# Routed-expert rows inside a hybrid layer: one tile's top-k choice moved into the next projections, and one ring of row buffers kept through the closing loop

### What does this kernel compute?

```python
def peer(xn, w_pq, sub_keys, expert_u, expert_v):
    q = (xn @ w_pq).reshape(B, L, PEER_HEADS, 2, PEER_HALF)
    s = jnp.einsum('blhpc,hpkc->blhpk', q, sub_keys)        # 2 x 128 scores per head
    sv, si = lax.top_k(s, PEER_TOPK)                        # best 16 of each half
    cand = (sv[..., 0, :, None] + sv[..., 1, None, :]).reshape(B, L, PEER_HEADS, 256)
    cv, ci = lax.top_k(cand, PEER_TOPK)                     # best 16 of the pair sums
    i1 = jnp.take_along_axis(si[..., 0, :], ci // PEER_TOPK, axis=-1)
    i2 = jnp.take_along_axis(si[..., 1, :], ci % PEER_TOPK, axis=-1)
    experts, gates = i1 * N_KEYS + i2, jax.nn.softmax(cv, axis=-1)
    ...
    h = jnp.einsum('ped,pd->pe', expert_u[experts], xn)
    return jnp.einsum('pe,ped->pd', jax.nn.gelu(h) * gates, expert_v[experts])
```

### What does the change do?

The block `choose` of part one goes away. Its steps are dealt out between the twelve convolution chunks of part two's projections, which carry 64 rows (before 34 there and 32 in the block), two before and two after each choice step. The scores of that tile wait in the still unused half of `y`. The list of pair sums has 80 entries per head (those that can hold the best 16) and no longer 256, in all choices, with more small index operations to decode a place in it. The closing loop uses the nine ring buffers and seven more, GpSimd issues its first nine rows at the end of the last `choose`, before the barrier, and `AHEAD` is 5 instead of 2. The rows that VectorE sums itself begin after part two's projections.

```diff
--- before.py
+++ after.py
@@ -53,7 +53,10 @@
 DRING, RING, SMALL, PAIR = 4, 9, 12, 2
-AHEAD = 2
+AHEAD = 5
+GROUPS = 5
@@ -146,7 +149,7 @@
         self.acc, self.out, self.uv = acc, out, dram["expert_uv"]
-        self.ring = t.sb("ring", [P, RING, 2 * D])
+        self.ring = whole.sb("ring", [P, RING, 2 * D])
         self.dots, self.acts = t.sb("dots", [P, SMALL]), t.sb("acts", [P, SMALL])
@@ -158,8 +161,8 @@
         self.summed, self.due, self.sums = whole.sem("summed"), [0, 0], 0
-        first = SHARE["score_own"] + SHARE["choose"]
-        last = first + SHARE["project"] + SHARE["delta_rule"] + SHARE["attention"] + SHARE["out_project"]
+        first = SHARE["score_own"] + SHARE["project"]
+        last = first + SHARE["delta_rule"] + SHARE["attention"] + SHARE["out_project"]
         last += SHARE["score_and_choose"] * 3 // 5
@@ -183,12 +186,13 @@
-    def pool(self, pool, n):
+    def pool(self, pool, n, last=False):
...
         self.granted += n
-        for i in self._next("pool", min(self.granted + AHEAD, self.total) - self.at["pool"]):
+        end = self.total + RING if last else min(self.granted + AHEAD, self.total)
+        for i in self._next("pool", end - self.at["pool"]):
             k = i % RING
@@ -303,11 +307,11 @@
-SHARE = {"project": 34, "delta_rule": 60, "attention": 44, "out_project": 16, "score_and_choose": 40,
-         "score_own": 14, "choose": 32, "choose_last": 112}
-def project(nc, dram, cst, keep, W, mix, part, beats):
+SHARE = {"score_own": 14, "project": 64, "delta_rule": 62, "attention": 44, "out_project": 16, "score_and_choose": 40,
+         "choose": 112}
+def project(nc, dram, cst, keep, W, mix, part, beats, choice_of=None):
@@ -329,6 +333,7 @@
         NB = (REST + WCOLS - 1) // WCOLS
+        choice = choice_of(t, hs[:].rearrange("p a b -> p (a b)")) if choice_of else None
         OTHERS = ("triu", "maskT", "mask", "levels", "norm_sum", "cos", "sin", "iota16")
@@ -385,17 +390,22 @@
                 act.activation(hist[:, c, :], raw[:, c % 2, TP:TP + CONV - 1], ACT.Copy).then_inc(s["tail_s"], 1)
-                mix.act(act, act_beats.get(c, 0))
+                mix.act(act, act_beats.get(("c", c), 0))
+                if choice and c in (3, 8):
+                    choice.exps(act, c // 5)
+                mix.act(act, act_beats.get(("d", c), 0))
             act.wait_ge(s["conved"], QC)
...
             for m in range(len(jobs)):
-                mix.act(act, act_beats.get(QC + m, 0))
+                mix.act(act, act_beats.get(("r", m), 0))
             act.wait_ge(s["silued"], QC)
...
             link = chain(dve, s["dch"])
+            if choice:
+                choice.start(dve)
             if part == 0:
@@ -436,13 +446,16 @@
                 ins.then_inc(s["conved"], 1)
-                mix.dve(dve, beats.get(c, 0))
+                mix.dve(dve, beats.get(("c", c), 0))
+                if choice and c < 10:
+                    choice.step(dve, c)
+                mix.dve(dve, beats.get(("d", c), 0))
             for m, (a, jj) in enumerate(jobs):
...
                                 ).then_inc(s["rest_s"], 1)
-                mix.dve(dve, beats.get(QC + m, 0))
+                mix.dve(dve, beats.get(("r", m), 0))
             dve.wait_ge(s["rest_s"], len(jobs))
...
@@ -1315,17 +1328,20 @@
-    def __init__(self, t, cst, scores, idx, gates, tt):
+    def __init__(self, t, cst, scores, idx, gates, tt, scratch=None):
         K, B = TOPK, 4
...
         self.sif = t.sb("sif", [P, 2 * B, K])
-        self.cand, self.cleft = t.sb("cand", [P, B, K, K]), t.sb("cleft", [P, B, K * K])
-        self.left = self.cleft[:, :, 0:KEYS]
+        if scratch is None:
+            scratch = t.sb("choice_scratch", [P, 2048])[:]
+        self.hot = scratch[:, 0:1024].rearrange("p (a b) -> p a b", b=K)
+        self.cand = scratch[:, 1024:1024 + B * GROUPS * K].rearrange("p (a b) -> p a b", a=B)
+        self.cleft = scratch[:, 1536:2048].rearrange("p (a b) -> p a b", a=B)
         self.cv, self.ci = t.sb("cv", [P, B, K]), t.sb("ci", [P, B, K], U32)
         self.ab, self.abf = t.sb("ab_i", [P, 2, B, K], U32), t.sb("ab_f", [P, 2, B, K])
-        self.hot = self.cand[:].rearrange("p h a b -> p (h a) b")
+        self.low, self.shift = t.sb("low", [P, B, K], U32), t.sb("shift", [P, B, K], U32)
         self.pick = t.sb("pick", [P, 2, B * K])
@@ -1357,25 +1373,34 @@
         B, b = self.B, part * self.B
-        self.top16(dve, [self.scores[:, self.tt % 2, 2 * B * g + b + i, :] for i in range(B)],
-                   [self.left[:, i, :] for i in range(B)],
+        self.top16(dve, [self.scores[:, 2 * B * g + b + i, :] for i in range(B)],
+                   [self.cleft[:, i, :] for i in range(B)],
                    [self.sv[:, b + i, :] for i in range(B)], [self.si[:, b + i, :] for i in range(B)])
...
         dve.tensor_copy(self.sif[:], self.si[:])
-        for i in range(B):
-            ins = dve.tensor_tensor(self.cand[:, i, :, :], sv[:, 2 * i, :].unsqueeze(2).to_broadcast([P, K, K]),
-                                    sv[:, 2 * i + 1, :].unsqueeze(1).to_broadcast([P, K, K]), ALU.add)
+        for m in range(GROUPS):
+            a, n = (0, 1) if m == 0 else (1 << (m - 1), 1 << (m - 1))
+            w = K // n
+            ins = dve.tensor_tensor(self.cand[:, :, m * K:(m + 1) * K].rearrange("p h (a b) -> p h a b", a=n),
+                                    sv[:, 0::2, a:a + n].unsqueeze(3).to_broadcast([P, B, n, w]),
+                                    sv[:, 1::2, 0:w].unsqueeze(2).to_broadcast([P, B, n, w]), ALU.add)
         self.link(ins)
-        self.top16(dve, [self.cand[:, i, :, :].rearrange("p a b -> p (a b)") for i in range(B)],
-                   [self.cleft[:, i, :] for i in range(B)],
+        self.top16(dve, [self.cand[:, i, :] for i in range(B)],
+                   [self.cleft[:, i, 0:GROUPS * K] for i in range(B)],
                    [self.cv[:, i, :] for i in range(B)], [self.ci[:, i, :] for i in range(B)])
...
         dve.tensor_tensor(gt, self.cv[:], self.cv[:, :, 0:1].to_broadcast([P, B, K]), ALU.subtract).then_inc(self.cv_s, 1)
-        dve.tensor_scalar(self.ab[:, 0, :, :], self.ci[:], 4, None, ALU.logical_shift_right)
-        self.link(dve.tensor_scalar(self.ab[:, 1, :, :], self.ci[:], 15, None, ALU.bitwise_and))
+        a, b, low, shift = self.ab[:, 0, :, :], self.ab[:, 1, :, :], self.low[:], self.shift[:]
+        dve.tensor_scalar(low, self.ci[:], 15, 16, ALU.bitwise_and, ALU.bitwise_or)
+        self.link(dve.tensor_scalar(shift, self.ci[:], 4, None, ALU.logical_shift_right))
+        self.link(dve.tensor_scalar(shift, shift, -1.0, 5.0, ALU.mult, ALU.add))
+        self.link(dve.tensor_tensor(a, low, shift, ALU.logical_shift_right))
+        self.link(dve.tensor_tensor(b, a, shift, ALU.logical_shift_left))
+        self.link(dve.tensor_tensor(b, b, low, ALU.bitwise_xor))
+        self.link(dve.tensor_scalar(b, b, 15, None, ALU.bitwise_and))
         self.link(dve.tensor_copy(self.abf[:], self.ab[:]))
@@ -1387,6 +1412,18 @@
         link(dve.tensor_reduce(self.pick[:, o, :], hot, AX, ALU.add))
+    def step(self, dve, n):
+        g, n = n // 5, n % 5
+        if n < 2:
+            self.halves(dve, g, n)
+        elif n == 2:
+            self.pairs(dve, g)
+        else:
+            self.sub_keys(dve, n - 3)
+        if n == 4:
+            self.rows(dve, g)
@@ -1422,7 +1459,7 @@
         s = {n: t.sem("e_" + n) for n in names}
-        choice = Choice(t, cst, scores, idx, gates, xt[0])
+        choice = Choice(t, cst, scores[0], idx, gates, xt[0])
@@ -1484,8 +1521,9 @@
                     act.wait_ge(s["sc_mm"], j + 1)
-                    act.activation(scores[:, :, j, :], bank[:, 4 + j % 2, 0:N * P].rearrange("p (a b) -> p a b", a=N),
-                                   ACT.Copy).then_inc(s["sc_s"], 1)
+                    for i2 in range(N):
+                        ev = act.activation(scores[i2][:, j, :], bank[:, 4 + j % 2, i2 * P:(i2 + 1) * P], ACT.Copy)
+                    ev.then_inc(s["sc_s"], 1)
                     if own and j == 12:
@@ -1527,13 +1565,13 @@
         t = Tools(nc, ctx)
-        choice = Choice(t, cst, scores, idx, gates, tt)
+        choice = Choice(t, cst, scores[1], idx, gates, tt)
         upto = lambda a, b: sum(beats.get(k, 0) for k in range(a, b))
...
         def _(pool):
-            mix.pool(pool, upto(0, 10))
+            mix.pool(pool, upto(0, 10), tt == XT - 1)
@@ -1569,12 +1607,14 @@
         ident, done = cst["ident"], mix.at["pe"]
-        assert done % BIG == 0 and set(mix.at.values()) == {done}
+        assert done % BIG == 0 and mix.at == {"pool": done + RING, "dve": done, "act": done, "pe": done}
         stage = t.sb("stage", [P, 2, BIG], I32)
-        ring = t.sb("big_ring", [P, BIG, 2 * D])
+        more = t.sb("more_ring", [P, BIG - RING, 2 * D])
+        ring = [mix.ring[:, (done + k) % RING, :] if k < RING else more[:, k - RING, :] for k in range(BIG)]
```

(41 more changed lines are left out.)

### What did one profiled run look like?

The page is one execution under the profiler, slowest core; times in us unless marked ns, Lnnn a source line. Parts: engine busy times, 40 slices in busy tenths (PEclk is TensorE's granted clock), DMA queues, the critical chain, the costliest instruction groups (busy, mean ns, idle before and its releaser), DMA issues. The chain is left out here.

```text
span 2136.6 us, 19888 instructions
## 1 busy us (share of the span) xinstructions
PE 1611.5 (75%) x6163; PEld 995.9 (47%) x6163; DVE 1319.5 (62%) x2884; ACT 597.3 (28%) x1620; POOL 662.1 (31%) x526
## 2 busy tenths in 40 slices
PE   8878856898567866869458779867877757877777
PEld 6668735675224653658235457522333323333332
DVE  4246644128995856998586467987667534555554
ACT  2211232112233714242447422322323201111111
POOL 0000000003242434343243244433444354455550
PEclk9959975699888987989777889988999979999999
DMA  4200000236797978676678789879999989999997
GB/s 166 75 1 1 1 31 0 88 130 242 306 384 286 367 296 336 238 294 229 234 259 312 285 362 396 322 309 422 406 421 406 377 366 420 421 421 420 420 421 291
DMA packets 88210, 596.28 MB, mean 279 GB/s; under 512 B 11268, under 2 KB 14468, under 8 KB 16952
## 3 DMA queue, kind: packets, MB, share of 16 engines
q0 software_dynamic: 73728, 536.90, 62.2%
q1 hardware_dynamic: 13240, 57.46, 7.4%
q10 hardware_dynamic: 1152, 0.81, 0.1%
HBM read 593.04 MB, written 2.10 MB: 279 GB/s over the span
## 5 line engine op out<-in xcount | busy, mean ns | idle before, releaser
L197 POOL DMA_INDIRECT ring<-in_expert_uv,idx x352 | 461.9, 1312 | 1231.1 <-DVE gates L1405 506.4
L288 PE MATMUL acc<-ring,diag 128*128 128x512 f32 x1056 | 534.3, 658 | 167.2 <-ACT diag L271 144.0
L240 DVE CUSTOM_DVE_ANT_0 ring<-ring,y 128x1024 f32<-128x1024 f32 x352 | 419.0, 1222 | 114.4 <-DMA ring<-in_expert_uv,idx 112.7
L288 PEld LDWEIGHTS acc<-ring,diag 128*128 128x128 f32 x1056 | 213.9, 211 | 448.4 <-issue 447.4
L1660 PE MATMUL acc<-big_ring,big_diag 128*128 128x512 f32 x640 | 309.8, 641 | 104.6 <-ACT big_diag L1647 104.6
L1624 DVE CUSTOM_DVE_ANT_0 big_ring<-big_ring,y 128x1024 f32<-128x1024 f32 x160 | 195.8, 1225 | 187.2 <-DMA big_ring<-in_expert_uv,stage 187.2
L1660 PEld LDWEIGHTS acc<-big_ring,big_diag 128*128 128x128 f32 x640 | 127.5, 204 | 286.9 <-issue 150.2
L1605 POOL DMA_INDIRECT big_ring<-in_expert_uv,stage x160 | 195.9, 1224 | 179.9 <-PE acc L1660 148.2
L262 ACT ACTIVATE acts<-dots 128x2 f32<-128x2 f32 x176 | 35.6, 202 | 469.7 <-DVE dots L240 423.4
L1459 PE MATMUL key_banks<-xnT,w_blocks 128*128 128x256 f32 x512 | 119.3, 388 | 1.6 <-DVE xnT L1503 1.6
L217 DVE SCALAR_TENSOR_TENSOR h<-ring,weights,h 128x1024 f32<-128x1024 f32 x88 | 112.8, 1282 | 12.3 <-ACT weights L265 6.9
(11 more groups left out here) (284 smaller groups left out, 1955.0 us busy)
## 6 DMA issues: line engine op xcount, KB each, us to landing
w_blocks<-in_w_in SPq DMA_DIRECT2D x18, 1024.0 KB, 6.8
w_blocks<-in_w_pq SPq DMA_DIRECT2D x16, 1024.0 KB, 6.7
w_blocks<-in_w_out SPq DMA_DIRECT2D x8, 1024.0 KB, 6.8
ring<-in_expert_uv,idx POOLq DMA_INDIRECT x352, 10.5
big_ring<-in_expert_uv,stage POOLq DMA_INDIRECT x160, 27.5
h<-in_x SPq DMA_DIRECT2D x4, 512.0 KB, 5.6
keysT<-in_keysT SPq DMA_DIRECT2D x2, 1024.0 KB, 4.8
out<-h SPq DMA_DIRECT2D x4, 512.0 KB, 3.1
```

What stands on the lines that cost most here:

```text
L197: pool.indirect_dma_start(self.ring[:, k, :], None, self.uv, row).then_inc(self.full[k], 16)
L240: dve.tensor_tensor_reduce(out=self.ring[:, k, 0:D], in0=self.ring[:, k, 0:D], in1=self.xn[:, tt, :], scale=1.0, scalar=0.0, op0=ALU.mult, ...
L288: mm = pe.matmul(self.acc[:, a * 512:(a + 1) * 512], self.diag[:, m % DRING, :], self.ring[:, k, D + a * 512:D + (a + 1) * 512], start=ins ...
```

### How long did it take before?

| | |
|---|---|
| time, median of 3 | 2142.85 us (2136.12 to 2145.05) |
| the profiled execution's own time | 2138.4 us, span 2136.6 us |
| TensorE busy | 1611.5 us (75%) |
| VectorE busy | 1319.5 us (62%) |
| ScalarE busy | 597.3 us (28%) |
| GpSimd busy | 662.1 us (31%) |
| mean rate of the transfers | 279 GB/s |
| wait of GpSimd until the first row can be fetched | 506.4 us |

### What was expected?

The prediction took VectorE to bound the choice, TensorE most of the projections, and transfers everything from 1435 us to the end. It summed 2142.85 - 27 - 4 - 11 - 8 = 2093 us, 80% range 2065 to 2120.

### What happened to the run time?

The kernel now needs 0.69% less time.

The changed kernel takes 2127.61 us (median of 6 runs, 2125.81 to 2130.02), the kernel before in the same rounds 2143.09 us: a ratio of 0.9931, with a 95% interval of 0.9917 to 0.9945. That is 15 us faster, where 50 us were forecast, and it lies above the range of 2065 to 2120 us.

The account below looks back on a forecast made before the run.

Parts of the forecast that it names:

- the last term: At the borders other than the closing one: five rows in hand instead of two give perhaps 8 us more.
- The merged stage: Choice inside part two's projections: TensorE about 175 us, VectorE about 160, 215 to 225 us in all, 27 us gained.
- The 247 us of before: Choice and projection stages before the change, counted from 553 to 800 us, for 66 rows.
- 27 + 4: 27 us gained by choice and projections in one stage, 4 us of pair work before the first fetch.
- The closing border: Before the closing loop: nine fetches issued early fill some 12 us of idle transfers, so 11 us come off the end.
- The strongest way to slower: In the projections: choice steps delay convolution, ScalarE's evictions and TensorE; 275 us rather than 220, end at about 2150 us.

### Why was the prediction wrong?

The forecast was 2093 us, from four terms: 27 us for part one's second choice merged into part two's projections, 4 us for the shorter lists ahead of the first fetch, 11 us for the transfers that no longer stand idle before the closing loop, and 8 us for five fetches in hand at each other border instead of two. Measured were 2127.61 us, a ratio of 0.9931 to before.

**The step that failed is the last term, and its sign.** It said that "Five rows in hand instead of two at the other borders give perhaps 8 us more". They cost 21 us: with the changed kernel's AHEAD (the rows that GpSimd may fetch beyond those dealt to a stage) put back from 5 to 2 and nothing else, it ran at 0.9833 of before instead of 0.9931. AHEAD 5 alone in the old kernel made that one 27 us slower (2166.21 us, ratio 1.0124). This is the main cause of the small gain.

The mechanism: each stage ends with a barrier of all engines, and the barrier waits for a DRAIN with which GpSimd ends its part. That DRAIN is not over until the rows that GpSimd has issued are in. At the merged stage's end of the changed kernel it lasted 12.0 us, to 781.1 us, while the last row landed at about 778.5 us and the other engines had finished at 769.05 us. At the changed kernel's seven borders the release came 1.1 to 3.3 us after the last landing. Call the time for which TensorE, VectorE and ScalarE are finished and wait the held time. With two fetches beyond the stage's own, the last one lands about when the other engines finish (at seven borders of the old kernel they were held 8.4 us in sum, at six of the changed kernel with AHEAD 2 9.9 us); with five it lands later than they do (46.0 us at the same six). So AHEAD 5 added 36 us of held time for a loss of 21 us. The other 15 us came back inside the stages; fuller buffers at their start are the likely reason, which no run isolates. The prediction treated a fetch across a border as free for the engines that wait there.

**The merged stage came out at the forecast length, partly by luck.** The prediction took TensorE's 175 us and VectorE's 160 us of work, and 215 to 225 us for the stage. Busy were 186 and 153 us; the stage took 216.4 us with the choice moved alone and 224.4 in the changed kernel, where 12.5 us of it are held time at its end. Two readings under it were off. The 247 us of before were counted from 553 us, but the border stands at 560.5 us and the two stages took 239.8 us; the gain inside them was thus 23 us with the choice moved alone, and not 27. And TensorE's 177.5 us of before do not hold 66 rows but 52 (208 products at four a row), since VectorE summed the other 14. The merged stage gives TensorE 12 rows more, 23 us at the prediction's own price of 1.94 us a row, where it allowed for none. Only 8.5 us of that appeared (185.58 against 177.04 us): a row cost 1.81 us instead of 1.95 at a granted clock of 0.94 against 0.89, and TensorE's other work shrank as well.

The prediction feared that each choice step would delay the convolution, so that the stage would take 275 us. Nothing of that size was seen. The choice move with its shorter lists, alone, was worth 29 us (2111.44 us, ratio 0.9864), where 27 + 4 had been forecast. The first fetch came 3.8 us earlier, against 4.

**One part of that sum was missing, and a gain the forecast left out made up for it.** With the choice moved alone, the delta rule is 8.3 us longer (239.4 against 231.1 us), with 62 rows instead of 60, four more of them summed by TensorE; in the changed kernel it is 15.1 us longer, of which the held time at its end explains 7 (8.7 against 1.7 us). Single traces of the same instructions differ by up to 4.8 us in this stage, but all with 62 rows lie at 239 us or above. A run that gave two of the sums at this stage's start from TensorE back to VectorE was not faster but slower (2113.12 us, delta rule 249.9 us), so the idea that TensorE's sums at the start do it is not borne out, and no cause is shown. On the other side, the score stage with its shorter lists fell from 146.2 to 141.5 us with the choice alone, and the last choice from 291.0 to 287.9 us.

**The closing border was right in its idea, but the idle time was filled only in part.** The forecast was that nine fetches issued before the last border, into ring buffers kept for the closing loop, fill an idle time of some 12 us in the transfers, worth 11 us. The windows over the gap, before and after (window, length, busy time by engine, granted clock, DMA share, GB/s):

```profile
1703.00:1716.00 13.00, 7.34 (x16) 2.87 (x16) 2.47 (x4) 2.66 (x10) 0.58 (x2) 0.97 0.11 45
1719.00:1727.00 8.00, 0.00 (x0) 0.00 (x0) 0.83 (x1) 0.00 (x0) 0.67 (x2) 0.50 0.24 99
```

By the DMA shares of 0.11 and 0.24 the transfers stood idle for 11.6 us before and still for 6.1 us after. The reason is the same as at the other borders: all engines are held 17.4 us until the nine rows have landed, and GpSimd can issue its next fetch only 18.9 us after the ninth (1707.65 to 1726.53 us), 3 us after that one has landed. The prediction had nothing of a wait for landings here either. Taking the kept ring away from the changed kernel cost 9 us (ratio 0.9975 against 0.9931); at AHEAD 2 it is worth 7 us (0.9864 against 0.9833). With intervals of 5 to 7 us on these two differences, both agree with the 5.5 us of idle time that went.

**The range was too narrow on the upper side** because all four terms had been given the same sign. The strongest way to slower in the prediction was about the merged stage. The one that happened, that issuing more before a barrier delays the barrier, was not among its cases.

### What carries over to other kernels?

Before fetches are pulled ahead across a barrier, look at what the barrier waits for: compare the landing of the last fetch, and the end of the DRAIN of the engine that issued it, with the moment the other engines finish, and issue ahead only as many as land by then. Here two were better than none (12 us slower) and than five (21 us slower). Where the transfers themselves are the limit on both sides, as before the closing loop, the held engines lose little and fetching ahead pays, though less than the idle time before promises, as the barrier leaves a gap of its own (6.1 us of idle transfers, from 11.6).

### What did the runs show of the hardware that was not expected?

A barrier of all engines was not passed while gathers issued by GpSimd were in flight, though none of the waiting engines needed their rows: GpSimd's last issue was over at 770.31 us, the last landing came at about 778.5 us and the release at 781.6 us. What held it was GpSimd's DRAIN at the block's end, recorded from 769.1 to 781.1 us. It ended 0.5 to 4.6 us after the last landing at every border of all eight kernels. Where it ended before the other engines did, as in the changed kernel with no fetches ahead, these were held 3.8 us at six borders together. The same fetch of 1.05 MB took from 5.4 to 18.5 us from issue to landing at the seven borders of the changed kernel, and the release moved with it.
